# MLP0's first product by seven quarter products for eight, S5 preparation in pieces, and the context's end states first

## The edit

In the first product of MLP0, two hidden tiles and 512 tokens are now a pair: a 2 x 2 product of quarters (half the contraction, 128 columns, 256 tokens), formed by seven products of 256 tokens out of sums and differences. VectorE forms four weight sums per pair, four token sums once, and adds the products out of PSUM; ScalarE copies the first product and does ReLU and Square. The S5 parameters, powers and matrices are cut into pieces that stand between the pairs and blocks. Four of the eight end-state matrices stay in the ring and four go to `big` before S5 begins; all eight context steps come before the eight latent steps; the latents' turned copies write runs of eight. Many constants move into one tile, `early`.

```diff
+    def tensor_mlp0_pairs(self, T, half):
+        ...
+        for p in range(self.PAIRS):
+            a, b, c = (3 * (p % 2) + j for j in range(3))
+            ...
+            product(a, 0, w[:, 0:4, 0:P], h[:, 0:4, 0:N_LAT], None)
+            product(a, 1, w[:, 4:8, 0:P], h[:, 4:8, 0:N_LAT], "scalar")
+            T.hand([a], "vector")
+            if p:
+                fourth(p - 1, last)
+                T.first = True
+            free(b)
+            product(b, 0, weights(p, 0, w), tokens(p, 0), None)
+            product(b, 1, weights(p, 1, w), tokens(p, 1), "vector")
+            ...
+            product(c, 0, weights(p, 2, w), h[:, 4:8, N_LAT:TOK], None)
+            product(c, 1, weights(p, 3, w), tokens(p, 2), "vector")
+            ...
+    S5_BLOCKS = ({0: 6, 1: 13, 2: 19, 3: 27}, {6: 3, 7: 11})
+    def vector_mlp0_pairs(self, V, half):
+        ...
+            add(upper_left, a, 1, right, "vector_released")
+            if p:
+                lower_left(p - 1)
+            taken()
+            add(upper_right, b, 1, right)
+            taken()
+            add(left, c, 1, upper_right)
+            add(upper_right, b, 0, upper_right)
+            add(right, b, 0, left, "vector_released")
+            add(upper_right, c, 0, upper_right, "vector_released")
+            V.engine.sem_inc(self.sem("hidden_summed"), 1)
+            if p + 2 < self.PAIRS - 1:
+                weight_sums(p + 2)
+            if p == self.PAIRS - 2:
+                weight_sums(p + 1)
+            self.vector_mlp0_beside(V, half, p)
+        lower_left(p)
+    def vector_mlp0_beside(self, V, half, p):
+        ...
+            if p == 3:
+                self.vector_s5_turned_a(V)
+                self.vector_s5_angles(V)
+            ...
+            if p == 4:
+                self.vector_s5_poles(V)
+            if p == 5:
+                self.vector_s5_powers(V, range(2, 5))
+            if p == 6:
+                self.vector_s5_powers(V, range(5, CL + 1))
+            if p == 7:
+                self.vector_s5_scaled_b(V)
+                self.vector_s5_powers_for_ends(V)
+            return
+        if p in self.ENDS_BUILT_AT:
+            self.vector_s5_ends(V, 4 + self.ENDS_BUILT_AT.index(p))
+        if p in self.FROM_BUILT_AT:
+            self.vector_s5_from_state(V, 4 + self.FROM_BUILT_AT.index(p))
...
     def tensor_mlp0(self, T):
         h1 = self.h1T
         for half in range(2):
-            for f in range(16):
...
-                for k in range(KT):
-                    ins = self.mm(T, self.ps[:, b, :], w[:, k, (f % 2) * P:(f % 2 + 1) * P], self.hT[:, k, :],
-                                  k == 0, k == KT - 1)
...
+            self.tensor_mlp0_pairs(T, half)
...
     def vector_mlp0(self, V):
         for half in range(2):
-            for f in range(16):
...
-                V.engine.tensor_scalar(tmp, self.ps[:, b, :], 0.0, None, ALU.max).then_inc(self.sem("vector_released"), 1)
...
-                V.engine.tensor_tensor(self.h1T[:, f, :], tmp, tmp, ALU.mult).then_inc(self.sem("hidden_tiles"), 1)
...
+            self.vector_mlp0_pairs(V, half)
...
     def list_s5(self):
         self.slots.append("s5_stored")
-        for i, gb in enumerate(self.ENDS_ORDER):
-            if i == SLOTS - 1:
+        self.slots.append("ends_to_big")
+        for i in range(self.ENDS_IN_RING):
+            self.slots.append((self.s5_ends[self.ENDS_ORDER[i]].unsqueeze(1), P, SLOT))
+        for t in range(G // GB // 2):
+            if t == SLOTS - 1 - self.ENDS_IN_RING:
                 self.slots.append(range(GB))
...
+    def ends_users(self, n):
+        if n >= G // GB:
+            return "scalar", "scalar"
+        return "vector", self.by_parity(n)
...
     def vector_s5(self, V):
         e, lv = V.engine, self.levels
-        for gb in range(G // GB):
-            self.s5_drain_rows(V, 0, gb)
-            if gb:
-                self.s5_drain_ends(V, 1, gb - 1)
-        self.s5_drain_ends(V, 1, G // GB - 1)
+        self.s5_drain_all(V)
+        V.engine.wait_ge(self.sem("ends_from_scalar"), V.due("ends_from_scalar"))
```

More of the change, by code:

```diff
@@ L295, in sync_stream @@
                 self.turn_u(S, entry, (4, 5))
+                continue
+            if entry == "ends_to_big":
+                for i in range(self.ENDS_IN_RING, G // GB):
+                    S.engine.dma_start(self.ends_place(i), self.s5_ends[self.ENDS_ORDER[i]]).then_inc(self.sem("ends_in_big"), 16)
                 continue
@@ new lines, in mlp0_weight_sum, with product, free, tokens @@
+    def mlp0_weight_sum(self, p, j, w):
+        if j == 3:
+            return w[:, 0:4, P:2 * P]
+        if p % 2 and p < self.PAIRS - 1:
+            place = self.h1T[:, 13 + j, :]
+        else:
+            place = (self.early[:, 1024:1536], self.early[:, 1536:2048], self.ada_rows[:, 1, :])[j]
+        return place.rearrange("p (k n) -> p k n", k=4)
+    def tensor_mlp0_pairs(self, T, half):
+        first_pair = lambda p: (half, p) == (0, 0)
+        def product(bank, place, lhs, rhs, user):
+            out = self.ps[:, bank, place * N_LAT:(place + 1) * N_LAT]
+            for k in range(4):
+                ins = self.mm(T, out, lhs[:, k, :], rhs[:, k, :], k == 0, k == 3)
+            if user:
+                ins.then_inc(self.sem("psum_for_" + user), 1)
+        def free(bank):
+            T.engine.wait_ge(*T.freed(bank))
+        def tokens(p, j):
+            if first_pair(p):
+                T.engine.wait_ge(self.sem("token_sums"), T.due("token_sums"))
+            return self.mlp0_token_sum(j)
+        def weights(p, j, w):
+            T.engine.wait_ge(self.sem("down_sums"), T.due("down_sums"))
+            return self.mlp0_weight_sum(p, j, w)
+        def fourth(p, w):
+            a = 3 * (p % 2)
+            free(a)
+            product(a, 0, w[:, 4:8, P:2 * P], tokens(p, 3), "vector")
+            T.hand([a], "vector")
+        h, last = self.hT, None
+        for p in range(self.PAIRS):
+            a, b, c = (3 * (p % 2) + j for j in range(3))
+            slot = self.tile_opens(T) if p else self.tile_begins(T)
+            w = self.ring[:, slot, :].rearrange("p (k n) -> p k n", n=256)
+            free(a)
+            product(a, 0, w[:, 0:4, 0:P], h[:, 0:4, 0:N_LAT], None)
+            product(a, 1, w[:, 4:8, 0:P], h[:, 4:8, 0:N_LAT], "scalar")
+            T.hand([a], "vector")
+            if p:
[4 more added lines that the diff above has]
+            product(b, 1, weights(p, 1, w), tokens(p, 1), "vector")
+            T.hand([b], "vector")
+            self.tensor_mlp0_beside(T, half, p, 0)
+            free(c)
+            product(c, 0, weights(p, 2, w), h[:, 4:8, N_LAT:TOK], None)
+            product(c, 1, weights(p, 3, w), tokens(p, 2), "vector")
+            T.hand([c], "vector")
+            self.tensor_mlp0_beside(T, half, p, 1)
+            last = w
+        fourth(p, last)
@@ new lines, in tensor_mlp0_beside @@
+    def tensor_mlp0_beside(self, T, half, p, late):
+        if half == 0:
+            if late and p < 2:
+                self.tensor_gate(T, 0, [(5, p)], [6, 7])
+            if late and p == 3:
+                self.tensor_s5_turn_a(T)
+            if late and p in (4, 5):
+                for n in (2 * p - 8, 2 * p - 7):
+                    self.tensor_s5_turn_c(T, n)
+            return
+        at = p if late else p - 1
+        if at in self.ENDS_AT:
+            for m in ((0, 1) if late else (2, 3)):
+                self.tensor_s5_ends(T, 4 + self.ENDS_AT.index(at), m)
+        if late and p in self.LAGS_AT:
+            self.tensor_s5_lags(T, 4 + self.LAGS_AT.index(p))
@@ new lines, in tensor_mlp0_block, with vector_mlp0_token_sum @@
+    def tensor_mlp0_block(self, T, half, block):
+        for gb, first in self.S5_BLOCKS[half].items():
+            if first <= block < first + 4:
+                self.tensor_s5_ends(T, gb, block - first)
+            if block == first + 4:
+                self.tensor_s5_lags(T, gb)
+    def vector_mlp0_token_sum(self, V, j):
+        first, second = self.hT[:, 0:4, 0:N_LAT], self.hT[:, 0:4, N_LAT:TOK]
+        third, fourth = self.hT[:, 4:8, 0:N_LAT], self.hT[:, 4:8, N_LAT:TOK]
+        sums = [self.mlp0_token_sum(i) for i in range(4)]
+        in0, in1 = ((second, first), (fourth, sums[0]), (fourth, second), (third, sums[1]))[j]
+        V.engine.tensor_tensor(sums[j], in0, in1, ALU.subtract).then_inc(self.sem("token_sums"), 1)
+        V.engine.wait_ge(self.sem("token_sums"), V.due("token_sums"))
@@ new lines, in vector_mlp0_weight_sum @@
+    def vector_mlp0_weight_sum(self, V, half, p, j):
+        tile = self.mlp0_tiles[half] + p
+        if j == 0:
+            V.engine.wait_ge(self.sem(f"slot{tile % SLOTS}_loaded"), 16 * (tile // SLOTS + 1))
+        w = self.ring[:, tile % SLOTS, :].rearrange("p (k n) -> p k n", n=256)
+        first, second = w[:, 0:4, 0:P], w[:, 0:4, P:2 * P]
+        third, fourth = w[:, 4:8, 0:P], w[:, 4:8, P:2 * P]
```

(170 more changed lines are left out.)

176 lines of the change are left out of this document (85 added, 91 removed).

## The program it belongs to

```python
def squared_relu_mlp(h, w1, w2):
    return jnp.square(jax.nn.relu(h @ w1)) @ w2      # h: 512 x 1024, w1: 1024 x 4096
...
def s5_mixer(h_c, h_l, p_f, p_b, d_skip, w_glu, need_ctx):
    ...
    y_cf, x_cf = s5_scan(u_c, ab_f, bb_f, c_f, x0)
    y_cb, x_cb = s5_scan(u_c[:, ::-1], ab_b, bb_b, c_b, x0)
    y_lf, _ = s5_scan(u_l, ab_f, bb_f, c_f, x_cf)
    y_lb, _ = s5_scan(u_l[:, ::-1], ab_b, bb_b, c_b, x_cb)
```

## Baseline

| | |
|---|---|
| time, median of 3 | 2465.02 us (2464.89 to 2465.79) |
| profiled execution: time, span | 2466.3 us, 2464.3 us |
| TensorE busy | 2321.7 us, 94% of the span |
| VectorE busy | 1324.3 us, 54% |
| ScalarE busy | 423.3 us, 17% |
| GpSimd busy | 205.5 us, 8% |
| chain that ended last | TensorE 82%, VectorE 11%, ScalarE 2%, issue 2%, DMA 1%, GpSimd 1% |
| mean granted TensorE clock | 0.974 of full speed |

### Its profile

The page is one execution under the profiler, slowest core; times in us unless marked ns, Lnnn a source line. Parts: engine busy times, 40 slices in busy tenths (PEclk is TensorE's granted clock), DMA queues, the critical chain, the costliest instruction groups (busy, mean ns, idle before and its releaser), DMA issues.

```text
span 2464.3 us, 27851 instructions
## 1 busy us (share of the span) xinstructions
PE 2321.7 (94%) x10818; PEld 1515.9 (62%) x10818; DVE 1324.3 (54%) x2569; ACT 423.3 (17%) x933; POOL 205.5 (8%) x396
## 2 busy tenths in 40 slices
PE   7999889999999976899999999889999999988998
PEld 3445554444444443468678866658867876656885
DVE  2136743286464039134548763358767775147775
ACT  2122532001011025210001101321101110132110
POOL 1000001205546020000001000000000000000000
PEclk9999999999999986999999999999999999999999
DMA  7546303324444239534556554325455554614543
GB/s 279 203 151 236 137 18 83 90 69 154 154 150 156 88 100 378 168 123 141 160 194 193 154 169 128 128 86 185 152 165 173 166 159 146 187 35 154 169 139 102
DMA packets 253506, 371.05 MB, mean 151 GB/s; under 512 B 24838, under 2 KB 182016, under 8 KB 248640
## 3 DMA queue, kind: packets, MB, share of 16 engines
q1 hardware_dynamic: 235856, 332.30, 41.6%
q0 software_dynamic: 16752, 36.44, 4.6%
q10 hardware_dynamic: 768, 0.53, 0.1%
HBM read 345.10 MB, written 22.02 MB: 149 GB/s over the span
## 4 chain that ended last, share of the span: by engine, by line
PE 82%; DVE 11%; issue 2%; ACT 2%; DMA 1%; POOL 1%; SPq 0%; DVEq 0%; ACTq 0%; POOLq 0%
PE banks L222 73%; DMA weights<-in_ada_w 1%; PE banks L2734 1%; PE banks L3346 1%; PE banks L1381 1%; PE banks L447 1%; DVE big L2822 1%; PE banks L2084 1%; POOL big L1828 1%; PE banks L3332 0%; PE banks L2497 0%; PE banks L1059 0%; PE banks L1415 0%; DVE normed_rows L1682 0%; DVE big L2809 0%
## 5 line engine op out<-in xcount | busy, mean ns | idle before, releaser
L222 PE MATMUL banks<-weights,big 128*128 128x256 f32 (+4 forms) x2128 | 576.9, 442 | 11.3 <-DVE big L1073 9.4
L222 PE MATMUL banks<-weights,h_columns 128*128 128x256 f32 (+4 forms) x1664 | 537.5, 478 | 13.7 <-issue 5.5
L222 PEld LDWEIGHTS banks<-weights,big 128*128 128x128 f32 (+2 forms) x2128 | 339.9, 185 | 207.6 <-issue 139.1
L222 PEld LDWEIGHTS banks<-weights,h_columns 128*128 128x128 f32 x1664 | 317.0, 193 | 212.5 <-issue 154.2
L222 PE MATMUL banks<-h_columns,weights 128*128 128x512 f32 (+1 forms) x1024 | 338.9, 491 | 4.2 <-ACTq L2522 2.4
L222 PEld LDWEIGHTS banks<-h_columns,weights 128*128 128x128 f32 x1024 | 195.6, 193 | 133.7 <-issue 115.0
L222 PE MATMUL banks<-big 128*128 128x256 f32 x1040 | 235.6, 383 | 15.2 <-DVE big L2809 8.2
L222 PEld LDWEIGHTS banks<-big 128*128 128x128 f32 x1040 | 199.5, 192 | 44.8 <-issue 8.9
L2856 DVE TENSOR_TENSOR big<-banks,big 128x256 f32<-128x256 f32 x308 | 130.2, 423 | 91.5 <-PE banks L222 85.9
L2150 POOL DMA_DIRECT2D s_inside<-kernel_lags x256 | 127.4, 506 | 42.9 <-ACT statistics L2134 40.6
L222 PE MATMUL banks<-normed_rows,big 128*128 128x384 f32 (+2 forms) x384 | 119.7, 447 | 2.8 <-issue 1.9
(11 more groups left out here) (482 smaller groups left out, 2255.1 us busy)
## 6 DMA issues: line engine op xcount, KB each, us to landing
weights<-in_mlp_w SPq DMA_DIRECT2D x52, 1024.0 KB, 5.4
weights<-in_ada_w SPq DMA_DIRECT2D x48, 1024.0 KB, 8.6
weights<-in_ffn_w_gate SPq DMA_DIRECT2D x44, 1024.0 KB, 5.4
weights<-in_ffn_w_up SPq DMA_DIRECT2D x44, 1024.0 KB, 5.5
weights<-in_ffn_w_down SPq DMA_DIRECT2D x48, 768.0 KB, 4.3
weights<-in_w_out SPq DMA_DIRECT2D x12, 1024.0 KB, 6.1
weights<-in_mlp_w SPq DMA_DIRECT2D x16, 768.0 KB, 4.4
weights<-in_w_in SPq DMA_DIRECT2D x16, 768.0 KB, 4.4
```

What stands on the lines that cost most here:

```text
L222: ins = T.engine.matmul(out, lhsT, rhs, start=start, stop=stop)
```

## Expected

The prediction took TensorE to bound MLP0. Pairs saving 26.7 us, less 4 us of new waits, plus 9 us from S5's order, made 32 us, so 2433 us, with 2424 to 2444 us as the range.

## On the chip

New time over old: 0.9856, so faster.

The changed kernel takes 2429.44 us (median of 4, 2428.76 to 2430.23) against 2464.95 us for the kernel before (median of 4): a ratio of 0.9856 with a 95% interval of 0.9839 to 0.9874. It is 35.5 us faster. The prediction was 2433 us, with 2424 to 2444 as its range.

A forecast was written before the change was run, and what follows sets the result against it.

The forecast's parts named there:

- What a pair saves: MLP0's first product: seven products take 12.09 us against 13.76 us, saving 1.67 us in each of sixteen pairs, 26.7 us.
- VectorE's load: MLP0's pairs: VectorE drops 2.8 us and gains 5.7 us per pair, mostly hidden; 4 us of new waits allowed.
- S5's order: S5's end steps: with the context's eight steps first, the scan and what follows come earlier, counted as 9 us.
- the halving: S5's end steps: the tree needs eight of sixteen, half of 26.6 us; less drains, scan ends some 10 us earlier.
- the pace behind it: Behind S5's scan: modulation units and from-state loads must follow as fast, so 9 us were counted.
- the 32 us of the sum: Whole kernel: 26.7 - 4 + 9 = 32 us saved, so 2433 us.
- The way to the other side: MLP0's pairs: VectorE's 5.7 us in series would lose 91 against 36 us gained, 2520 us; slower by over 0.2%: 0.02.

The follow-up runs named there:

- a second profile: The changed kernel itself, nothing altered, measured and profiled again: 2427.37 us, ratio 0.9849 to the kernel before.
- the first measurement: The changed kernel as first measured, against the kernel before: 2429.44 us, ratio 0.9856.

## Looking back

### Why the prediction held, and where two of its terms were off

**The main cause.** The kernel became 35.5 us faster (2464.95 to 2429.44 us) mainly because TensorE, which is busy for 451 of the 466 us of MLP0 and the way to S5's first product, forms seven quarter products instead of eight in each of sixteen pairs. With one product per pair formed a second time, and everything else of the change kept, that stretch grew from 466.1 to 492.3 us, where the kernel before needs 493.7 us, and the time rose by 24 us to 2453.5 us. That is 12.6 us under the kernel before beside it: the rest of the gain. S5's new order is a part of that (4.2 us where it was tried alone); what the other part is stays open.

**What a pair saves** was forecast as 1.67 us: a unit of the second block's FFN, also 28 matmuls of 256 tokens, takes 12.09 us, and two hidden tiles 6.88 us each; together 26.7 us. This held: pairs take 12.09 us in the chain, and TensorE's busy time in MLP0 fell by 26.8 us. A shape that the kernel runs elsewhere was the right price list.

**VectorE's load** was put at 5.7 us per pair, hidden but for 4 us of waits. The prices held (weight sums 0.692 us, additions 0.424 us) and so did the hiding: 2.5 us of waits came. What the forecast left out is that the kernel before waited too: 1.7 us for the first S5 matrix and 1.3 us for S5's parameters, waits that went or shrank with the new places of these pieces. So the term was about +0.5 instead of -4, and MLP0 gave 27.6 us in the traces where 22.7 were counted. Over all profiles the stretch takes 492.1 and 493.7 us with hidden tiles and 466.1 to 467.8 us with seven products, so 24 to 28 us. With S5's old end-state stage put back, so that MLP0's part is left alone, the kernel was 26.7 and 29.0 us faster than the kernel before.

**S5's order** was forecast as 9 us, and this step is the one that was off. From S5's first end step to the tree that adds up the context's states the kernel before takes 26.6 us for sixteen steps, eight of the context and eight of the latents in turn. The forecast halved this, as the tree needs only the context's eight, and let the rest of S5 follow. It did not ask whether the input of these steps arrives at twice the pace; it did not. The 64 copies that turn the input were being issued until 890.9 us, 8 us behind S5's first product, the slowest landing 7.5 us behind its issue. TensorE stood idle for 4.3 us ahead of the fifth step, and the next two steps took 1.93 us instead of 1.07, as the granted clock behind that pause was 0.50 of full speed until 899.4 us: its lower level, 1.2 of 2.4 GHz. The tree began 24.4 us behind S5's first product, not some 16, and the stretch from there to TensorE's resumption behind the scan fell from 80.5 to 78.3 us (76.3 us in a second profile).

With the context's steps reading only input that had landed, the tree began after 17.9 us and that stretch was 71.8 us, 8.7 us less than before, close to the 9 us of the forecast; the kernel took 2425.8 us. So the halving and the pace behind it were right, and the wait for the input was what was missing. In the time, the new order alone, put into the kernel before, is worth 4.2 us (1.0 to 6.9), in line with its stretch (3.5 us). Taken out of the changed kernel it costs 7.7 us (9.9 us against the first measurement), while the stretch there shows 3 to 5 us; this difference was not settled.

So in the first two traces MLP0 gave 4.9 us more than was counted and S5's stretch 6.8 us less: 29.7 us together, under the 32 us of the sum. The 35.5 us are reached because other stretches are shorter too, above all the second block by 6.6 us, which the forecast did not speak of. That the sum came within 3.5 us is in part luck.

**The way to the other side**, VectorE in series with TensorE, did not come about: between 685 and 735 us, in the second half's pairs, TensorE is busy 50.00 of 50.00 us beside 33.40 us of VectorE:

```profile
685.00:735.00 50.00, 50.00 (x415) 43.48 (x417) 33.40 (x52) 14.91 (x28) 18.16 (x36) 1.00 0.51 176
```

**What is not the change's.** Between the two profiles the second block, unchanged code, is 6.6 us shorter (1156.7 to 1150.1 us). One and the same kernel, with S5's old order, showed 1152.9 and 1157.2 us for it in two profiles on two chips, so this is no proven gain, and a decomposition of the 35.5 us is good to some us only. Whether the new S5 order shifts that stretch in the mean stays open: its five profiles lie at 1150.1 to 1154.4 us, the three of the old order at 1152.9 to 1157.2 us. The means are 3.6 us apart, about what separates the 7.7 us in the time from the stretch's 3 to 5 us.

### What to carry to other kernels

Where TensorE has no idle time and VectorE has some, trading an eighth of the products for sums on VectorE gave back nearly the whole eighth here, with sums and banks one pair ahead (without that lead it was not tried); price it by a shape the kernel already runs, and look for old waits that the new order dissolves. When steps are reordered so that a chain starts earlier, check the pace of what feeds them: steps that run twice as fast can outrun their inputs, and here the pause cost a second time through the lower clock behind it. A gain of a few us in code that the change does not touch is to be tried on repeated runs of one kernel before it is credited.

### What the runs showed of the hardware

The spread of one kernel's times goes with the granted clock: seventeen executions of the kernel before on one chip lie between 2457.21 us (mean granted clock 0.976) and 2470.60 us (0.971). The mixers of the second block have short pauses of TensorE, and the clock is not the same behind them from profile to profile. A stretch of the last mixer, with its attention, unchanged code with the same number of TensorE instructions, in the kernel before and after:

```profile
2127.67:2208.64 80.97, 70.32 (x453) 50.17 (x454) 30.86 (x78) 27.25 (x66) 0.00 (x0) 0.89 0.29 95
```

```profile
2096.35:2172.97 76.62, 65.59 (x453) 47.31 (x454) 31.03 (x78) 27.27 (x66) 0.00 (x0) 0.96 0.29 99
```

TensorE pauses for about 11 us in both; its busy time differs by 4.7 us, at a granted clock of 0.89 and 0.96. This one stretch holds 4.4 of the second block's 6.6 us. In two profiles of one kernel, too, TensorE was busy 6 us more in the second block in the longer one, for the same instructions. The Trainium skill, "TensorE: Matmul & The Clock Gate", in "What's actually happening", says that the monitor behind the clock runs freely and is not reset when a kernel starts, so that the place where the clock rises varies between runs; these profiles agree with it as far as so few can.

Of the small copies that turn S5's input (32 KB each), those that GpSimd issued before 885 us took 3.0 us (median) to land, those after 885 us, beside a load of 1 MB, 5.0 us. Whether the load is the reason was not tried.
